# Banded attention of a transformer layer: weighted values of odd steps placed before the next transpositions, and the first two score steps placed inside the last token tile

## The chip, the cores and the metric

The kernel runs on one core of one Trainium2 chip. The metric is the device time of one execution in microseconds (us), as the median of several runs.

## The reference

One layer of a diffusion backbone: 1024 latent tokens and 256 context tokens of width 1024, all in float32. After a modulated RMSNorm, one input projection feeds two groups of eight heads. One group is full attention (latent queries against all 1280 keys); the other is banded attention with sink logits and two key/value heads shared by four query heads each. This is the banded part, whose order the change touches:

```python
def swa_latent(q, k, v, k_ctx, v_ctx, sink):
    """Each latent query attends to latent keys within +-WINDOW (banded blocks),
    all context keys, and a per-head sink logit, in one softmax."""
...
    s_band = jnp.einsum('bnqhgd,bnkhd->bnhgqk', qb, kband, preferred_element_type=jnp.float32) * SWA_SCALE
    s_band = jnp.where(valid[None, :, None, None], s_band, NEG_INF)
    s_ctx = jnp.einsum('bnqhgd,bkhd->bnhgqk', qb, k_ctx, preferred_element_type=jnp.float32) * SWA_SCALE
...
    p = jax.nn.softmax(jnp.concatenate([s_band, s_ctx, s_sink], axis=-1), axis=-1)
...
    out = (jnp.einsum('bnhgqk,bnkhd->bnqhgd', p_band, vband)
           + jnp.einsum('bnhgqk,bkhd->bnqhgd', p_ctx, v_ctx))
    return out.reshape(B, S, SWA_HEADS * SWA_HD)
```

The heads' outputs are concatenated and go through an output projection and a gated residual, then a squared-ReLU MLP with a gated residual. Blocks are 128 queries, the window is 128, so a block sees three key tiles of 128 and two context tiles (two and two for the first and the last block).

## The kernel before, in words

The program is hand-ordered: each engine (PE = TensorE, ACT = ScalarE, DVE = VectorE, POOL = GpSimd, SP = the engine that issues the DMAs) has one list of instructions, written phase by phase, and semaphores tie the lists together. Every product of float32 numbers is made of two or three passes over a rounded high part and a low part ("splitting"): ACT copies a transposed tile out of PSUM as the high part (`hi_fill`), DVE subtracts it from the same tile for the low part (`lo_fill`), and only then is the PSUM bank free.

**Token phase.** Ten tiles of 128 tokens (t = 0, 1 context, 2 to 9 latent). For each tile PE does the input projection and two up-projections, ACT and DVE norm the results, PE transposes them (`fill` of the kinds s, sk for the banded queries and keys, k0, k1, q0, q1 for full attention), ACT and DVE split them, and SP spills the results to scratch in HBM (`spill`). Those six transpositions of a tile run between the projections of the next tile; those of the last tile, number 9, come alone, with nothing between them. When the last tile's projection is over, SP reloads the banded keys, queries and values from scratch (`sync_early`; what belongs to the last tile only in `sync_last`).

**Attention phase.** Steps s = 0 to 31 are banded: key head kv, query block blk and a pair of query heads; two steps (an even and the following odd one) make a unit u, whose values are summed into one PSUM bank. Steps 32 to 95 are the full heads. In a wide step (blk 1 to 6) a query head has five key tiles, in a narrow one (blk 0 and 7: steps 0, 1, 14 to 17, 30, 31) four. Step s does:

- PE `band_scores(s)`: scores of two heads into PSUM. Even steps take the columns 0 to 1279, odd steps 1280 to 2559 of five banks, so both use the middle bank; its part waits for the first exponential of step s-1 (`shared_read`). Between the heads PE does `third_fill(s-2)`, the transposition of the fifth tiles of step s-2.
- DVE `maximum(s)`: the row maxima, and the shift made of maximum and sink.
- ACT `band_exp`: two exponentials, one for each head; the second one releases `exped`.
- PE `fill(s,0)`, `fill(s,1)`: four transpositions each, issued after the scores of step s+1. They wait for `exped`, and a fill waits until the fill before the last one is emptied by DVE, as there are two banks for them.
- ACT `hi_fill`, DVE `lo_fill`: the high and low parts of the transposed probabilities.
- PE `values(u, half)`: a product of the probabilities of one of the unit's steps (half 0 the even, half 1 the odd) with the values.
- ACT `low(u)` copies the lower rows of the sum to SBUF, DVE `out(u)` adds the upper rows.

Everything about order is in the loops of `tensor`, `scalar` and `vector`. Before, PE's loop ends each step with the values of an earlier unit, after the fills:

```python
            if s and s != SUM_AT:
                fill(s - 1, 0)
                fill(s - 1, 1)
            if s >= 3:
                values((s - 3) // 2, 0 if s % 2 else 1)
```

Of the kernel before, what the change touches and what calls it, by code (L numbers as in the profile page):

```python
# [104 lines left out]
def token_phase(nc, A, scr, Z, att):  # L105
# [175 lines left out]
    def sync():  # L281
# [24 lines left out]
        def spill(t):  # L306
# [62 lines left out]
        for i in range(NT + 1):  # L369
            if 2 <= i < NT - 2:  # L370
                next_x(i)
            if i == NT:
                sp.wait_ge(z_ready, z_at(NT - 1) + 3)
                sp.wait_ge(vs_spilled, 16 * (NT - 1))
                sp.wait_ge(s_spilled, 16 * (NB - 1))
                sp.wait_ge(sk_spilled, 32 * (NT - 1))
                att.sync_early()
# [106 lines left out]
    def scalar():  # L484
# [135 lines left out]
        for i in range(NT + 1):  # L620
# [24 lines left out]
            if i:  # L645
                hi_fill("k0", i - 1)
                hi_fill("k1", i - 1)
                if lat(i - 1):
                    hi_fill("q0", i - 1)
                    hi_fill("q1", i - 1)  # L650
# [17 lines left out]
    def vector():  # L668
# [168 lines left out]
        for i in range(NT + 1):  # L837
# [15 lines left out]
            if i:  # L853
                if lat(i - 1):
                    lo_fill("s", i - 1)
                lo_fill("sk", i - 1)
            if i < NT:
# [6 lines left out]
            if i:  # L864
                lo_fill("k0", i - 1)
                lo_fill("k1", i - 1)
                if lat(i - 1):
# [14 lines left out]
    def tensor():  # L882
# [92 lines left out]
        for i in range(NT + 1):  # L975
# [37 lines left out]
            else:  # L1013
                for kind in ("s", "sk", "k0", "k1", "q0", "q1"):
                    fill(kind, i - 1)

    def tensor_over():

        pe.wait_ge(z_copied, z_at(NT - 1) + 3)
        pe.wait_ge(q_scaled, NB)  # L1020
        pe.wait_ge(k_scaled, NT)
        pe.wait_ge(v_low, NT)
# [7 lines left out]
def attention_phase(nc, A, scr, Z, tok, prep, me):  # L1030
# [152 lines left out]

    def sync_early():

        def load_k(kv):
            sp.dma_start(kb[:, kv, :, 0:CTX].bitcast(F32),
                         scr["sk"][kv, :, :, 0:CTX].rearrange("i p c -> p i c")).then_inc(k_loaded[kv], 16)
            sp.dma_start(kb[:, kv, :, CTX:KALL - P].bitcast(F32),
                         scr["sk"][kv, :, :, CTX + P:CTX + SEQ].rearrange("i p c -> p i c")).then_inc(k_loaded[kv], 16)  # L1190

        def load_q(i, n=2):
            sp.dma_start(qs[:, 2 * i:2 * i + n, :].bitcast(F32),
                         scr["sq"][NCT + 2 * i:NCT + 2 * i + n].rearrange("a p c -> p a c")).then_inc(q_loaded[i], 16)

        load_k(0)
        load_q(0)
# [80 lines left out]

    def tensor():
        MM = nc.tensor.matmul  # L1280

        def score(s, hh, chunk):
            kv, blk, pair = place(s)
            a, t, n, first, _ = chunk
# [907 lines left out]
```

## Time and profile before

| | us |
|---|---|
| time, median of 3 runs (1480.78 to 1483.22) | 1483.09 |
| the profiled execution's own time | 1481.2 |
| its span, first to last instruction | 1479.4 |
| PE busy | 1403.5 (95%) |
| DVE busy | 838.1 (57%) |
| ACT busy | 611.8 (41%) |
| POOL busy | 389.0 (26%) |
| token phase, last projection product of PE ends | 244.9 |
| banded steps, first score product to first transposition of step 31 | 258.9 to 391.7 |
| full heads | to about 665 |

The span is almost all PE time: a shortening or lengthening counts where PE has nothing to do. The two stretches with PE idle that the change touches are the end of the token phase (from 244.9 us) and the banded steps (259 to 392 us). The mean granted clock of TensorE over the span is 0.989 of full speed.

### The profile page before, as it was taken

How to read it: one execution, taken by the hardware profiler on the slowest of the kernel's cores; microseconds unless marked ns; L12 is line 12 of the kernel's file. 1: busy time of each engine (PE TensorE's matmuls, PEld its weight loads, DVE VectorE, ACT ScalarE, POOL GpSimd, SP SyncE). 2: the span in 40 equal slices, each digit the busy share in tenths (PEclk: the TensorE clock that was granted, in tenths of full speed). 3: DMA queues.
4: the chain of work that ended last, by engine and by line, in shares of the span. 5: the costliest groups of instructions: out<-in, count | busy, mean ns of one | idle time of the engine just before them, and what ended most of it. 6: DMA issues, size and time to landing. Idle time of an engine off the chain costs nothing.

```text
span 1479.4 us, 19175 instructions
## 1 busy us (share of the span) xinstructions
PE 1403.5 (95%) x7467; PEld 1182.9 (80%) x7467; DVE 838.1 (57%) x1143; ACT 611.8 (41%) x1194; POOL 389.0 (26%) x270
## 2 busy tenths in 40 slices
PE   3699997999999999999989999999999999999998
PEld 0488886888788998988877888888888888888887
DVE  1677786788887877775775335252343524344332
ACT  2456655777777777972223122040211303021120
POOL 4345654000099991401002111020110201011010
PEclk9989998999999999999999999999999999999999
DMA  9456657910156546201122111020201102021013
GB/s 331 145 155 171 177 148 232 288 25 1 35 179 204 181 124 181 67 1 58 41 72 88 43 57 58 28 85 0 85 28 57 57 27 86 0 70 43 30 42 114
DMA packets 123348, 141.03 MB, mean 95 GB/s; under 512 B 10225, under 2 KB 105217, under 8 KB 120465
## 3 DMA queue, kind: packets, MB, share of 16 engines
q1 hardware_dynamic: 122768, 140.08, 30.7%
q8 instruction: 44, 0.72, 0.2%
q14 instruction: 24, 0.19, 0.0%
q0 software_dynamic: 512, 0.04, 0.0%
HBM read 108.37 MB, written 31.74 MB: 95 GB/s over the span
## 4 chain that ended last, share of the span: by engine, by line
PE 72%; DVE 12%; ACT 10%; DMA 3%; issue 2%; SPq 1%; POOL 0%; DVEq 0%; ACTq 0%
PE f_ps L2012 23%; PE f_ps L2005 22%; PE a_ps L1334 7%; PE a_ps L1350 5%; PE a_ps L1378 4%; ACT s_pr L1435 3%; PE t_ps L923 2%; PE o_ps L1685 2%; DMA t_wm<-in_w_mod 2%; ACT s_pT L1429 2%; PE t_ps L912 2%; DVE s_nmx L1511 1%; PE t_ps L935 1%; ACT l_pr L1443 1%; DVE l_nb L1516 1%
## 5 line engine op out<-in xcount | busy, mean ns | idle before, releaser
L2012 PE MATMUL f_ps<-f_w,f_aT 128*128 128x512 f32 x1536 | 351.8, 390 | 0.7
L2012 PEld LDWEIGHTS f_ps<-f_w,f_aT 128*128 128x128 f32 x1536 | 287.9, 188 | 63.3 <-DVE mix L1988 3.6
L2005 PE MATMUL f_ps<-h,f_w 128*128 128x512 f32 x1440 | 327.8, 390 | 0.5 <-DVE f_w L1863 0.5
L2005 PEld LDWEIGHTS f_ps<-h,f_w 128*128 128x128 f32 x1440 | 270.4, 188 | 56.8 <-DVE f_w L1863 0.9
L1915 POOL TENSOR_TENSOR f_w2r<-f_w2r,f_g 128x1024 f32<-128x1024 f32 x32 | 80.2, 2505 | 612.6 <-DMA f_w2r<-in_w_mlp 612.6
L1988 DVE TENSOR_TENSOR mix<-mix,f_ps 128x512 f32<-128x512 f32 x112 | 72.0, 684 | 205.8 <-PE f_ps L2012 205.2
L1969 DVE TENSOR_TENSOR f_a<-f_r 128x1024 f32<-128x1024 f32 x32 | 59.1, 1846 | 184.0 <-ACT f_r L1945 184.0
L1932 ACT ACTIVATE f_w<-f_w2r 128x1024 fp32r<-128x1024 f32 x32 | 33.7, 1054 | 292.1 <-PE f_ps L2012 285.0
L1522 DVE TENSOR_TENSOR l_pT<-a_ps,l_pT 128x512 fp32r<-128x512 f32 (+1 forms) x192 | 109.0, 594 | 53.0 <-ACT l_pT L1429 53.0
L1334 PE MATMUL a_ps<-l_k,l_q 96*128 96x512 f32 (+1 forms) x576 | 136.5, 366 | 0.5 <-DVE l_mo L1543 0.5
L923 PE MATMUL t_ps<-w_in,t_h 128*128 128x416 f32 (+2 forms) x624 | 127.6, 351 | 1.5 <-DVE t_h L711 1.5
L1945 ACT ACTIVATE f_r<-f_ps 128x1024 f32<-128x1024 f32 x32 | 32.9, 1029 | 228.8 <-PE f_ps L2005 220.1
L1429 ACT ACTIVATE l_pT<-a_ps 128x512 fp32r<-128x512 f32 (+1 forms) x192 | 95.1, 525 | 39.2 <-PE a_ps L1350 38.9
L923 PEld LDWEIGHTS t_ps<-w_in,t_h 128*128 128x128 f32 x624 | 102.1, 189 | 7.8 <-issue 1.7
L1443 ACT ACTIVATE l_pr<-a_ps,l_nb 128x256 f32<-128x256 f32 (+1 forms) x128 | 100.4, 789 | 13.9 <-DVE l_nb L1516 11.6
L1334 PEld LDWEIGHTS a_ps<-l_k,l_q 96*128 96x128 f32 x576 | 95.5, 189 | 12.4 <-DVE l_mo L1543 0.7
L1516 DVE TENSOR_REDUCE l_nb<-a_ps 128x1 f32<-128x1280 f32 x64 | 94.9, 1482 | 3.9 <-PE a_ps L1334 3.4
L1350 PE MATMUL a_ps<-ident,l_pr 128*128 128x128 f32 x640 | 94.3, 276 | 2.4 <-DVE l_pT L1522 1.5
L1378 PE MATMUL a_ps<-l_pT,l_v 128*128 128x256 f32 x640 | 91.4, 290 | 1.1 <-DVE mix L1536 0.6
L1685 PE MATMUL o_ps<-o_w,o_mT 128*128 128x512 f32 x384 | 89.4, 392 | 2.6 <-DVE o_mT L1670 2.6
L1350 PEld LDWEIGHTS a_ps<-ident,l_pr 128*128 128x128 f32 x640 | 73.5, 141 | 18.1 <-DVE l_pT L1522 8.1
L1685 PEld LDWEIGHTS o_ps<-o_w,o_mT 128*128 128x128 f32 x384 | 71.5, 188 | 18.4 <-DVE o_mT L1670 3.8
(202 smaller groups left out, 1882.5 us busy)
## 6 DMA issues: line engine op xcount, KB each, us to landing
l_wg<-in_w_mod SPq DMA_DIRECT2D x8, 2048.0 KB, 8.0
f_w1r<-in_w_mlp SPq DMA_DIRECT2D x32, 512.0 KB, 4.1
f_w2r<-in_w_mlp SPq DMA_DIRECT2D x32, 512.0 KB, 4.6
t_wm<-in_w_mod SPq DMA_DIRECT2D x8, 1024.0 KB, 8.7
scratch_k<-t_kT SPq DMA_DIRECT2D x20, 384.0 KB, 4.5
l_k<-scratch_k SPq DMA_DIRECT2D x8, 960.0 KB, 11.6
scratch_q<-t_qT SPq DMA_DIRECT2D x16, 384.0 KB, 4.8
l_q<-scratch_q SPq DMA_DIRECT2D x8, 768.0 KB, 7.7
```

The costliest lines, as they stand in the source:

```text
L923: ins = MM(ps[:, ZB + n % 2, 0:w], hT[a][:, k, :], w_in[x][:, k, ZC[c]], start=(k == 0 and i == 0), stop=(k == KC - 1 and i == 2))
L1334: last = MM(fps[:, a0:a0 + hi - lo], qT[b][:, a, qt * P:(qt + 1) * P], kT[b][:, w, lo:hi], start=(i == 0), stop=(i == 2))
L1350: last = nc.tensor.transpose(ps[:, TB + n % 2, c * P:(c + 1) * P], x, ident[:, :])
L1378: last = MM(ps[:, OB, 0:2 * P], vm[h % 2][:, t, :], flat(l_pT[half][:, u % 2, t, :, :]), start=(half == 0 and t == 0), stop=(half == 1 and ...
L1429: nc.scalar.activation(hi_lo(s, k)[0], turned(s, k), ACT.Copy).then_inc(hi_ready, 1)
L1443: nc.scalar.activation(l_pr[:, odd, lo:hi], fps[:, a0 + lo:a0 + hi], ACT.Exp, bias=nb[:, odd:odd + 1], accum_out=l_sums[:, i, m % NB, m // ...
L1516: V.tensor_reduce(nb[:, s % 2:s % 2 + 1], fps[:, (s % 2) * KALL:(s % 2 + 1) * KALL], AX.X, ALU.max, negate=True).then_inc(shift_ready, 1)
L1522: V.tensor_tensor(lo, turned(s, k), hi.bitcast(F32), ALU.subtract).then_inc(emptied, 1)
L1685: last = nc.tensor.matmul(ps[:, YB[t % 2] + half, :], mT[:, t % 2, a, k, :], w_out[w][:, k, half * BANK:(half + 1) * BANK], start=(k == 0 ...
L1915: nc.gpsimd.tensor_tensor(w2r[:, :], w2r[:, :], g2[:, :], ALU.mult).then_inc(w2_gated, 1)
L2005: last = nc.tensor.matmul(ps[:, b + half, :], w1[:, slot, w, k, :], h2[x][:, k, half * BANK:(half + 1) * BANK], start=(k == 0 and i == 0), ...
L2012: last = nc.tensor.matmul(ps[:, DB[t % 2] + half, :], aT[x][:, f, t * P:(t + 1) * P], w2[w][:, f, half * BANK:(half + 1) * BANK], start=(f ...
```

## The change

Two edits. First, steps 0 and 1 of the banded attention (scores on PE, maxima on DVE, and the exponentials of step 0 on ACT) move from after the six transpositions of token tile 9 to between them, and the reloads that they need (first keys, first queries) move ahead of the spills of tile 8's queries. Secondly, in the banded steps the second half of a unit's values moves from after an even step's fills to between the scores and the fills of the next odd step, the first half moves one step later, and `low` and `out` move from even steps to odd steps; the fifth tile's high part is then always copied after both exponentials.

```diff
@@ spill(t) of SP, between the spills of k and q
+            if t == NT - 2:
+                sp.wait_ge(z_ready, z_at(NT - 1) + 3)
+                sp.wait_ge(s_spilled, 16 * (NB - 1))
+                sp.wait_ge(sk_spilled, 32 * (NT - 1))
+                att.sync_first()
...
@@ token phase, tensor(), last turn
-                for kind in ("s", "sk", "k0", "k1", "q0", "q1"):
-                    fill(kind, i - 1)
+                fill("s", i - 1)
+                fill("sk", i - 1)
+                pe.wait_ge(z_copied, z_at(NT - 1) + 3)
+                att.first_scores(0)
+                fill("k0", i - 1)
+                fill("k1", i - 1)
+                pe.wait_ge(q_scaled, NB)
+                pe.wait_ge(k_scaled, NT)
+                pe.wait_ge(v_low, NT)
+                att.first_scores(1)
+                fill("q0", i - 1)
+                fill("q1", i - 1)
...
+    def sync_first():
         load_k(0)
         load_q(0)
...
@@ attention phase, tensor()
-            if s < W:
-                band_scores(s)
-            elif s < S:
+            if 2 <= s < W:
+                band_scores(s, third_fill)
+            elif W <= s < S:
                 full_scores(s)
-            else:
+            elif s == S:
                 third_fill(s - 2)
+            if 5 <= s <= W + 1 and s % 2:
+                values((s - 5) // 2, 1)
             if s and s != SUM_AT:
                 fill(s - 1, 0)
                 fill(s - 1, 1)
-            if s >= 3:
+            if 4 <= s <= W and s % 2 == 0:
+                values((s - 4) // 2, 0)
+            if s > W:
                 values((s - 3) // 2, 0 if s % 2 else 1)
...
+    def first_exp():
+        band_exp(0, 1, shared_read)
+        band_exp(0, 0, exped)
...
@@ attention phase, scalar()
-            if s < W:
+            if 1 <= s < W:
                 band_exp(s, 1 - s % 2, shared_read)
-                if s % 2 == 0:
-                    if s >= 4:
-                        low((s - 4) // 2)
-                    if s:
-                        third_hi(s - 1)
+                if s % 2 == 1 and s >= 5:
+                    low((s - 5) // 2)
                 band_exp(s, s % 2, exped)
-                if s % 2 == 1:
-                    third_hi(s - 1)
...
@@ attention phase, vector()
-            if s <= W:
-                if s % 2 == 0 and s >= 4:
-                    out((s - 4) // 2)
-                if s and nfill[s - 1] == 3:
-                    lo_fill(s - 1, 2)
-            else:
+            if 5 <= s <= W + 1 and s % 2:
+                out((s - 5) // 2)
+            if s and nfill[s - 1] == 3:
                 lo_fill(s - 1, 2)
```

Here is PE's order in the middle of the wide steps before the change. The products into a_ps from s_k and s_q are scores, those from edger add the band's mask, those from ident and s_pr are transpositions (x8: two fills, x2: the third), and those from s_pT and s_v are values.

```order
L1350 MATMUL a_ps<-ident,s_pr 128x128 x8
L1373 MATMUL a_ps<-s_pT_137,s_v 128x512 x5
L1288 MATMUL a_ps<-s_k,s_q 128x256 x4
...
L1288 MATMUL a_ps<-s_k,s_q 128x256 x2
L1350 MATMUL a_ps<-ident,s_pr 128x128 x8
L1373 MATMUL a_ps<-s_pT_138,s_v 128x512 x5
```

And the same place after the change, beginning with the fills of an odd step.

```order
L1372 MATMUL a_ps<-ident,s_pr 128x128 x8
L1395 MATMUL a_ps<-s_pT_137,s_v 128x512 x5
L1303 MATMUL a_ps<-s_k,s_q 128x128 x2
...
L1303 MATMUL a_ps<-s_k,s_q 128x256 x2
L1395 MATMUL a_ps<-s_pT_138,s_v 128x512 x5
L1372 MATMUL a_ps<-ident,s_pr 128x128 x8
```

Five products with values stood behind each group of eight transpositions; now the two groups of five stand one on either side of the scores of an odd step, and behind the transpositions of an even step the scores follow at once.

ACT's order over two wide steps before (an even step begins where L1455, the copy `low`, is between the two exponentials L1435; L1429 is `hi_fill`, with 128x256 the fifth tiles'):

```order
L1429 ACTIVATE s_pT_137<-a_ps 128x4x128 x2
L1435 ACTIVATE s_pr,s_sums<-a_ps,s_shift 128x640
L1455 ACTIVATE a_ot<-a_ps 64x512
L1429 ACTIVATE s_pT_137<-a_ps 128x256
L1435 ACTIVATE s_pr,s_sums<-a_ps,s_shift 128x640
L1429 ACTIVATE s_pT_137<-a_ps 128x4x128 x2
L1435 ACTIVATE s_pr,s_sums<-a_ps,s_shift 128x640 x2
L1429 ACTIVATE s_pT_137<-a_ps 128x256
```

After the change, where the step with the copy, now L1484, is an odd one:

```order
L1465 ACTIVATE s_pT_137<-a_ps 128x4x128 x2
L1455 ACTIVATE s_pr,s_sums<-a_ps,s_shift 128x640
L1484 ACTIVATE a_ot<-a_ps 64x512
L1455 ACTIVATE s_pr,s_sums<-a_ps,s_shift 128x640
L1465 ACTIVATE s_pT_137<-a_ps 128x256
L1465 ACTIVATE s_pT_137<-a_ps 128x4x128 x2
L1455 ACTIVATE s_pr,s_sums<-a_ps,s_shift 128x640 x2
L1465 ACTIVATE s_pT_137<-a_ps 128x256
```

The copy of the sum's lower rows went from even to odd steps, and the fifth tiles' copy went from between the two exponentials of the even step to behind them.

At the end of the token phase PE's order after the change is this (t_sn, t_kn and t_qn are the last tile's rows for banded heads, full keys and full queries; before, the three lines from ident stood together, ahead of all scores):

```order
L920 MATMUL t_ps<-ident,t_sn 128x128 x6
L1303 MATMUL a_ps<-s_k,s_q 128x256 x4
L1306 MATMUL a_ps<-edger,identr 128x128
L1303 MATMUL a_ps<-s_k,s_q 128x256 x4
L1306 MATMUL a_ps<-edger,identr 128x128
L920 MATMUL t_ps<-ident,t_kn 96x128 x8
L1303 MATMUL a_ps<-s_k,s_q 128x256 x4
...
L920 MATMUL t_ps<-ident,t_qn 96x128 x8
L1372 MATMUL a_ps<-ident,s_pr 128x128 x8
```

Both score steps moved ahead of transpositions that were in front of them.

## Rows read from the trace of the kernel before

**Rows 1.** Chain that ended last, one pair of wide steps: start us, us, what

```profile
369.36 0.59 ACT a_ot L1455
...
371.19 0.67 PE a_ps L1350 x4
...
373.03 1.55 ACT s_pr L1435 x4
374.59 0.39 ACT s_pT L1429
375.00 0.43 DVE s_pT L1522
375.43 1.43 DVE s_nmx L1511
...
377.99 0.59 ACT a_ot L1455
```

**Rows 2.** Timeline of PE, wide steps: start us, us, line, operands, count, idle before

```profile
307.19 0.64 PE L1288 MATMUL a_ps<-s_k,s_q 128*128 128x256 f32 x4
...
309.06 1.03 PE L1350 MATMUL a_ps<-ident,s_pr 128*128 128x128 f32 x8
309.85 1.40 PE L1373 MATMUL a_ps<-s_pT,s_v 128*128 128x512 f32 x5
311.09 0.34 PE L1288 MATMUL a_ps<-s_k,s_q 128*128 128x128 f32 x2
...
336.81 1.09 PE L1350 MATMUL a_ps<-ident,s_pr 128*128 128x128 f32 x8 [0.74 <-ACT s_pr L1435]
```

**Rows 3.** Timeline of ACT, an even wide step and its successor's first exponential

```profile
334.34 0.80 ACT L1435 ACTIVATE s_pr<-a_ps,s_shift 128x640 f32<-128x640 f32 x1 [0.20 <-DVE s_shift L1514]
...
335.25 0.59 ACT L1455 ACTIVATE a_ot<-a_ps 64x512 f32<-64x512 f32 x1
335.87 0.80 ACT L1435 ACTIVATE s_pr<-a_ps,s_shift 128x640 f32<-128x640 f32 x1
...
338.53 0.80 ACT L1435 ACTIVATE s_pr<-a_ps,s_shift 128x640 f32<-128x640 f32 x1
```

**Rows 4.** Waits between engines, 258 to 390 us: total us, times, longest

```profile
PEld a_ps L1350 <- DVE s_pT L1522: 0.6, 2, 0.3
```

**Rows 5.** Timeline of PE, narrow steps

```profile
323.82 0.63 PE L1288 MATMUL a_ps<-s_k,s_q 128*128 128x256 f32 x4
...
324.95 1.09 PE L1350 MATMUL a_ps<-ident,s_pr 128*128 128x128 f32 x8
```

**Rows 6.** Timeline of ACT, second exponentials of step 3 and of step 31

```profile
273.22 0.80 ACT L1435 ACTIVATE s_pr<-a_ps,s_shift 128x640 f32<-128x640 f32 x1
...
390.21 0.70 ACT L1435 ACTIVATE s_pr<-a_ps,s_shift 128x512 f32<-128x512 f32 x1
```

**Rows 7.** Timeline of PE from the last token tile's transpositions to step 0's

```profile
248.57 1.44 PE L912 MATMUL t_ps<-ident,t_sn 128*128 128x128 f32 x6 [3.67 <-DVE t_sn L762]
...
258.88 1.19 PE L1288 MATMUL a_ps<-s_k,s_q 128*128 128x256 f32 x4 [1.81 <-DVE t_qT L729]
...
264.23 1.10 PE L1350 MATMUL a_ps<-ident,s_pr 128*128 128x128 f32 x8 [1.26 <-ACT s_pr L1435]
```

**Rows 8.** Engines from 252 to 256 us: busy us (count), granted PEclk, DMA share, GB/s

```profile
252.00:256.00 4.00, 2.79 (x12) 2.13 (x13) 2.15 (x4) 1.36 (x2) 0.36 (x1) 0.50 1.06 376
```

**Rows 9.** Timeline of SP's queue, the spills of token tile 8's queries

```profile
242.08 0.97 SPq L326 DMA_DIRECT2D scratch_q<-t_qT  x2
```

**Rows 10.** DMA issued at 246.0 us: KB, us to landing

```profile
s_q<-scratch_sq SPq DMA_DIRECT2D x1, 1024.0 KB, 8.5
```

**Rows 11.** Timeline of ACT, an early load of an activation table

```profile
14.14 0.19 ACT L487 ACTIVATION_READ_ACCUMULATOR t_junk<-t_x 128x1 f32 x1
14.34 1.28 ACT L610 ACT_TABLE_LOAD   x1
15.63 0.20 ACT L610 ACTIVATE t_stx<-t_stx 128x2 f32<-128x2 f32 x1
```

More of the change, by code:

```diff
@@ new lines, in attention_phase, with score @@
+    MM = nc.tensor.matmul
+    def score(s, hh, chunk):
+        kv, blk, pair = place(s)
+        a, t, n, first, _ = chunk
+        q = qs[:, blk, (kv * GRP + 2 * pair + hh) * P:(kv * GRP + 2 * pair + hh + 1) * P]
+        cut = first is not None and (first == 0 or first + n == 3)
+        for i in range(2):
+            ins = MM(fps[:, a:a + n * P], q, kb[:, kv, i, t * P:(t + n) * P], start=(i == 0), stop=(i == 1 and not cut))
+        if cut:
+            d0, d1 = (0, 1) if first == 0 and n < 3 else (2 - first, 3 - first) if first and n < 3 else (0, 3)
+            ins = MM(fps[:, a + d0 * P:a + d1 * P], identr[:, :], edger[:, (first + d0) * P:(first + d1) * P],
+                     start=False, stop=True)
+        return ins
@@ new lines, in band_scores @@
+    def band_scores(s, third=None):
+        kv, blk, pair = place(s)
+        if pair == 0:
+            if blk == 0:
+                pe.wait_ge(k_loaded[kv], 32)
+            if kv == 0 and blk % 2 == 0:
+                pe.wait_ge(q_loaded[blk // 2], 16)
+            if kv == 0 and blk == NB - 2:
+                pe.wait_ge(last_loaded, 64)
+        if s >= 2:
+            pe.wait_ge(exped, s - 1)
+        todo = [(hh, c) for hh in ((0, 1) if s % 2 == 0 else (1, 0)) for c in chunks(s, hh)]
+        for i, (hh, c) in enumerate(todo):
+            if i and hh != todo[i - 1][0] and s >= 2:
+                third(s - 2)
+            if not c[4]:
+                ins = score(s, hh, c)
+        for hh, c in todo:
+            if c[4]:
+                if s:
+                    pe.wait_ge(shared_read, s)
+                ins = score(s, hh, c)
+        ins.then_inc(scored, 1)
@@ L1424, in scalar_consts, with band_exp @@
         nc.scalar.activation(edger[:, :], edge[:, :], ACT.Copy).then_inc(rounded, 1)
+    def band_exp(s, hh, done):
+        kv, blk, pair = place(s)
+        w, h = width(s), kv * GRP + 2 * pair + hh
+        act.wait_ge(shift_ready, s + 1)
+        nc.scalar.activation(s_pr[:, s % 2, hh, 0:w], fps[:, at(s, hh):at(s, hh) + w], ACT.Exp,
+                             bias=shift[:, blk, h:h + 1], accum_out=sums[:, blk, h:h + 1]).then_inc(done, 1)
+    def first_exp():
+        band_exp(0, 1, shared_read)
+        band_exp(0, 0, exped)
     def scalar():
@@ L1429, in hi_fill @@
             nc.scalar.activation(hi_lo(s, k)[0], turned(s, k), ACT.Copy).then_inc(hi_ready, 1)
-        def band_exp(s, hh, done):
-            kv, blk, pair = place(s)
-            w, h = width(s), kv * GRP + 2 * pair + hh
-            act.wait_ge(shift_ready, s + 1)
-            nc.scalar.activation(s_pr[:, s % 2, hh, 0:w], fps[:, at(s, hh):at(s, hh) + w], ACT.Exp,
-                                 bias=shift[:, blk, h:h + 1], accum_out=sums[:, blk, h:h + 1]).then_inc(done, 1)
         def full_exp(s):
```

112 lines of the change are left out of this document (41 added, 71 removed).

## The prediction

> **What bounds the kernel now.** I read the page first: TensorE is busy for 95% of the span, so the change can only act where TensorE waits. Then the chain of waits over the banded steps, then the timelines of TensorE, ScalarE and VectorE side by side, and last the end of the token phase.
>
> In the wide steps the chain repeats every pair of steps, from one copy of a sum's lower rows to the next: 377.99 - 369.36 = 8.63 us [rows 1]. It goes over all three engines: second exponential of the even step, four transpositions (0.67), two high parts, two exponentials of the odd step (1.55), the fifth tiles' high part (0.39) and low part (0.43), the maximum of the next even step (1.43), its first exponential, the copy. TensorE isn't the limit: it stands 0.74 us at the even step's transpositions, because the second exponential is not done [rows 2]. What it needs itself for one step is 0.79 for eight transpositions (309.06 to 309.85), 1.24 for values (309.85 to 311.09) and 1.87 for scores with the third fill (307.19 to 309.06), which is 3.90, or 7.80 for a pair [rows 2]. So 0.83 us of each pair is slack on TensorE, and the question is what the new order does with it.
>
> At the end of the token phase TensorE stands 3.67 us before the last tile's first transpositions, and 1.81 before the first scores [rows 7]. Its granted clock there is 0.50, the level of 1.2 GHz [rows 8].
>
> **The pair of wide steps, after.** I follow TensorE's list from the start of an odd step's transpositions, taken as 0; that is 0.06 after the end of the second exponential (in the trace 335.87 to 336.81 is 0.94 from that exponential's start to the transpositions [rows 2, 3]).
>
> - First four transpositions: to 0.42. The next four need the bank of the fifth tiles' fill. That is now emptied after both exponentials in every step: high part 0.39, low part 0.43 [rows 1], so at about 0.84; the last four end at 1.27. The trace has such a wait only twice, 0.6 us in all [rows 4], because before there the transpositions come late or the fifth tiles early. Bounds of this stall: 0 (done at 0.79 as now) and 0.48. I take 0.48, as nothing else delays the transpositions at this place.
> - First half of a unit's values, 1.24: 2.51. Scores of the next odd step with the third fill, 1.87: 4.38. Their inputs are there: the first exponential of the even step starts at about 0.39 + 0.43 + 1.43 + 0.4 = 2.6, the second is over at 4.2 [rows 1].
> - Second half of the values, 1.24: 5.62. Only now come the even step's transpositions, 1.4 us after their input is ready. Before, they started at once.
> - From there the way back to 0: transpositions to first exponential 338.53 - 336.81 = 1.72, first exponential to copy 0.91, copy to second exponential 0.62, that to the next transpositions 0.94 [rows 2, 3]. Sum 4.19, so the pair takes 9.81 us.
>
> TensorE meanwhile has transpositions and scores, 0.79 + 1.87, and then waits for 1.5 us, since it has no values left there. So the change moves 1.24 us of work from a place where ScalarE was busy anyway to a place ahead of what ScalarE waits for, and the copy, 0.62, stays between the same two exponentials on which TensorE waits. The even step's exponentials pass one another without the copy, and this gain is lost since TensorE isn't free for them. A pair goes from 8.63 to 9.81, by 1.18. With no stall for the fifth tiles it is 9.33, by 0.70.
>
> **All banded steps.** From the end of the exponentials of step 3 (273.22 + 0.87 = 274.1) to those of step 31 (390.21 + 0.79 = 391.0) before takes 116.9 us [rows 3, 6]. After, by the same sum: eight pairs that are wide throughout, 78.5. Two wide ones whose values have four tiles, so 0.25 less for each half, 9.31 each (steps 3 to 5 and 19 to 21): 18.6. Steps 17 to 19 have no fifth tiles behind them and four-tile values: 0.85 + 0.99 + 1.71 + 0.99 + 4.19 = 8.7. Narrow scores take 1.13 (323.82 to 324.95 [rows 5]), some 1.35 with a third fill, and exponentials of 512 columns 0.1 less each: steps 13 to 15 and 29 to 31 9.1 each, 15 to 17 8.4. Together 132.4, which is 15.5 more.
>
> **The switch to the full heads.** At step 33 both halves now meet: the last half of unit 14 is placed before the fills of step 32, and behind these fills unit 15's first half waits for that unit's `out`. `low` and `out` of unit 14 can begin only behind these transpositions and their copies: 1.84 (371.19 to 373.03 [rows 1]) + 0.62 + about 0.85 for `out`, of which 0.79 is TensorE's own transpositions: a stall of 2.5. Since now a short wait may stand there too, I take 2.4 more; bounds 1 and 2.6. From step 34 on the order is what it was, and the full heads pass the delay on: TensorE is their bound.
>
> **The start.** The reloads are issued in the place of two query spills of 384 KB each, which take 0.97 from 242.08 [rows 9], or a little sooner, and no longer have these 768 KB before them. The queries for step 0 were issued at 246.0 and landed 8.5 later, at 254.5 [rows 10]. At the mean 376 GB/s of the stretch [rows 8] 768 KB are 2 us, and the issue is over 1 us earlier; I put the landing at 251.5, bounds 251 and 254.5. Then TensorE does, at half clock, step 0's scores 2.2 (twice the 1.19 of four products [rows 7], overlap off), key transpositions 2.1, step 1's scores 2.2, query transpositions 2.1 (six took 1.44 [rows 7]), then ScalarE's copy and VectorE's low part of the last of them 1.4: 261.5 to 262, where the transpositions of step 0 can start. Before it was 264.23 [rows 7], so 2.2 to 2.7 less; I take 2.2, with 0 (the loads land as late as now) and 5 (the clock back to its full level during this work) as bounds.
>
> The moved exponentials bring the load of their table with them. In the trace such a load stands between two instructions with nothing else around it: accumulator read to 14.33, load 14.34 to 15.62, next instruction 15.63 [rows 11]. It costs 1.28, and after the change it lies beside TensorE's scores of step 1, with about 1 us to spare. The Trainium skill, ScalarE: Activation LUTs, "What ACT_TABLE_LOAD costs", states 1283 ns for the load and some 1380 ns of draining on top. By the page's 2.66 the queries' copies would start 1.4 later, the start would bring 0.8 in place of 2.2, and the time would be 1.4 higher; the trace's row shows no drain, so the sum goes by the row.
>
> **Sum.** -2.2 + 15.5 + 2.4 = +15.7 us on the profiled execution's 1481.2 (its span 1479.4 and 1.8 around it): 1496.9. The median of before is 1483.09, 1.9 above that execution, within the scatter of the runs. I predict 1497, slower by about 1%. What a measurement of this kernel can tell from no change is 0.2%, or 3 us.
>
> **The rivals.**
>
> *Faster.* The moved values fill just the 0.74 that TensorE now waits [rows 2], and the pair goes to TensorE's own 7.80, or 8.03 with a quarter of a microsecond of waits left. For 14 pairs that is 8.5 to 11.5 us, with the start about 1470. For it speaks that the gap is real and lies right at the new place. Against it: the values take 1.24, not 0.74, and what stands behind the gap is the input of ScalarE's longest stretch, 4.19 until the next release of TensorE [rows 2, 3]. It decides from the point where the five terms between the releases (1.27, 1.24, 1.87, 1.24 and 4.19) are together below 8.63; they are 1.18 above. The Trainium skill, Perfetto Trace Analysis, "Optimization Strategy", says that a kernel with several regimes may gain by interleaving them; by it the start alone would pull the time down, to 1479. The start does that by 2.2 in my sum as well.
>
> *No stall for the fifth tiles.* If the low part is ready in time, ten pairs lose 0.48 less: 1492. For it: only two such waits now [rows 4].
>
> *The start brings nothing.* If the first queries land at 254.5 as now, the transpositions of token tile 9 stand behind the waiting scores, and their delay eats the gain: 1499; with the loads later still, 1501.
>
> *No change.* The band's delay would have to be absorbed by the full heads. These wait for TensorE alone, so I see no place for it.
>
> **How the numbers follow.** My forecast, stall and start near the values taken: 0.55. No stall: 0.18. Start brings nothing: 0.10. Faster: 0.09. No difference: 0.04. Slower for less, 3 to 8 us, from smaller parts of all of these: 0.04. The range from 1488 (no stall and a start that brings 5) to 1502 (nothing from the start, and 2.5 for waits that I don't see) holds the first three, 0.83. Slower by over 0.2% 0.87, within 0.2% 0.04, faster 0.09.
>
> **What would show it.** In the changed kernel's timeline of TensorE the even step's transpositions follow the values without a wait, and the wait is before the odd step's, some 1.5 us. Two copies of lower rows lie 9.8 us apart in wide steps; 9.3 says that there is no stall for the fifth tiles. VectorE's low part appears as a releaser of transpositions ten times or more. At step 33 TensorE waits about 2.5 for `out`. Step 0's transpositions start near 262, and 100% clock comes back near that time. The prediction is wrong if the even step's transpositions wait for an exponential as now, which would make the moved values free.

## The result, and the profile after the change

The changed kernel takes 1495.0 us (median of four runs, 1494.37 to 1498.08) against 1482.87 for the kernel before; the ratio is 1.0088, 95% interval 1.0075 to 1.010. I had said 1497.0, range 1488 to 1502. The profiled execution has a span of 1492.6, 13.2 more than before. Read at fixed points of the two traces, that is: last projection of keys and values 0.5 earlier (nothing of the change is ahead of it), from there to the second exponential of step 3 another 2.8 less, steps 3 to 31 13.8 more, the switch to the full heads 2.5 more, and 0.2 in the rest.

Page of the changed kernel, busy time of each engine:

```profile
PE 1408.1 (94%) x7467; PEld 1184.2 (79%) x7467; DVE 839.7 (56%) x1143; ACT 611.9 (41%) x1194; POOL 389.3 (26%) x270
```

The timeline of TensorE over one pair of wide steps answers to [rows 2]. L1372 are transpositions, L1395 values, L1303 scores. (A fence shows single rows; "..." stands for rows between them.)

```profile
354.61 1.39 PE L1372 MATMUL a_ps<-ident,s_pr 128*128 128x128 f32 x8 [0.86 <-ACT s_pr L1455]
355.75 1.40 PE L1395 MATMUL a_ps<-s_pT,s_v 128*128 128x512 f32 x5
356.99 0.34 PE L1303 MATMUL a_ps<-s_k,s_q 128*128 128x128 f32 x2
...
358.86 1.32 PE L1395 MATMUL a_ps<-s_pT,s_v 128*128 128x512 f32 x5
360.02 1.04 PE L1372 MATMUL a_ps<-ident,s_pr 128*128 128x128 f32 x8
360.81 0.72 PE L1303 MATMUL a_ps<-s_k,s_q 128*128 128x256 f32 x4
...
362.09 0.44 PE L1372 MATMUL a_ps<-ident,s_pr 128*128 128x128 f32 x2 [0.17 <-DVE s_pT L1550]
...
364.16 1.39 PE L1372 MATMUL a_ps<-ident,s_pr 128*128 128x128 f32 x8 [0.86 <-ACT s_pr L1455]
```

A pair is 364.16 - 354.61 = 9.55, in the forecast's terms 1.14 (first transpositions with the stall) + 1.24 + 1.87 + 1.16 + 4.14. At 360.02 the even step's transpositions follow the values without a wait. Before they waited, and the wait in a steady wide pair, the one of [rows 1], is 0.60; the 0.74 of [rows 2] belongs to the pair behind the narrow steps, which is 8.21 long and not 8.63. The kernel before:

```profile
371.19 1.09 PE L1350 MATMUL a_ps<-ident,s_pr 128*128 128x128 f32 x8 [0.60 <-ACT s_pr L1435]
```

In the changed kernel the transpositions' own work and the scores behind them are 2.66, so 1.48 of the last 4.14 is idle: 0.86 ahead of the odd step's transpositions, 0.17 at the third fill, the rest in small gaps.

The chain of waits over the same pair answers to [rows 1]: start, us, what.

```profile
353.05 0.59 ACT a_ot L1484
353.67 0.89 ACT s_pr L1455 x2
354.56 0.28 ACT s_pT L1465
354.86 0.43 DVE s_pT L1550
355.30 0.04 issue
355.34 0.66 PE a_ps L1372 x4
356.00 1.16 PE a_ps L1395 x5
...
359.02 1.16 PE a_ps L1395 x5
360.18 0.45 PE a_ps L1372 x4
...
362.60 0.59 ACT a_ot L1484
```

Before, TensorE had 0.67 of the chain in a pair; now both halves of the values and the scores are on it. The waits between the engines from 258 to 400 us, with [rows 4] for the kernel before (total, times, longest), show the low part as a releaser of transpositions (the 24 waits include those of the third fills, of which the pair above has one):

```profile
PE a_ps L1372 <- ACT s_pr L1455: 12.9, 14, 1.8
PEld a_ps L1372 <- DVE s_pT L1550: 8.1, 24, 0.7
```

The end of the token phase on TensorE answers to [rows 7], and three rows of ScalarE there to [rows 11]:

```profile
250.51 1.20 PE L1303 MATMUL a_ps<-s_k,s_q 128*128 128x256 f32 x4 [1.61 <-DMA s_q<-scratch_sq]
...
256.22 1.04 PE L920 MATMUL t_ps<-ident,t_qn 128*96 128x128 f32 x8
259.91 1.97 PE L1372 MATMUL a_ps<-ident,s_pr 128*128 128x128 f32 x8 [2.65 <-DVE t_qT L733]
```

```profile
255.32 1.28 ACT L1455 ACT_TABLE_LOAD   x1
256.62 0.69 ACT L1455 ACTIVATE s_pr<-a_ps,s_shift 128x512 f32<-128x512 f32 x1
...
257.96 1.07 ACT L541 ACTIVATE t_qT<-t_ps 96x512 fp32r<-96x512 f32 x2
```

SP's queue now has the reload of the first queries where [rows 9] had the spills, and it lands 7.9 after its issue (KB, us to landing), so at 250.4; compare [rows 10]:

```profile
242.51 0.47 SPq L1205 DMA_DIRECT2D s_q<-scratch_sq  x1
243.03 1.27 SPq L331 DMA_DIRECT2D scratch_q<-t_qT  x2
```

```profile
s_q<-scratch_sq SPq DMA_DIRECT2D x1, 1024.0 KB, 7.9
```

Windows, with the granted clock behind the engines' busy time, answer to [rows 8]:

```profile
252.00:256.00 4.00, 4.00 (x21) 3.93 (x21) 2.96 (x5) 2.04 (x3) 0.00 (x0) 0.51 1.07 375
256.00:258.00 2.00, 1.26 (x12) 1.01 (x10) 1.47 (x3) 1.99 (x6) 0.00 (x0) 1.00 1.03 414
...
260.00:262.00 2.00, 2.00 (x10) 2.00 (x11) 0.31 (x1) 0.68 (x2) 0.00 (x0) 0.50 1.03 396
...
300.00:330.00 30.00, 25.47 (x166) 22.37 (x165) 23.29 (x39) 21.46 (x49) 0.00 (x0) 0.96 0.01 3
330.00:360.00 30.00, 26.87 (x177) 23.55 (x176) 21.71 (x35) 19.68 (x45) 0.00 (x0) 0.98 0.00 1
```

The full clock is back at 256, then TensorE stands idle for 2.65 and is at the 1.2 GHz level again for the next transpositions. Between 300 and 360 us the clock also falls once, which it did not do before (1.00 in both stretches): TensorE is idle for 1.77 ahead of the transpositions at 326.96, in the narrow steps, the granted clock is down to 0.50 at 328 and back at 331.

Last, the switch at step 33: TensorE waits 2.48 for `out` of unit 14.

```profile
406.60 1.04 PE L1372 MATMUL a_ps<-ident,l_pr 128*128 128x128 f32 x8
410.11 1.15 PE L1395 MATMUL a_ps<-s_pT,s_v 128*128 128x512 f32 x4 [2.48 <-DVE mix L1558]
```

### The profile page after: what moved, and what is told of

It is laid out like the page before. It is cut to its first block, busy times and chain, and to the rows that moved or that the text cites. A ratio compares the mean times of both kernels' runs of the same rounds, so it can differ in the third digit from the quotient of the medians.

```text
span 1492.6 us, 19174 instructions
## 1 busy us (share of the span) xinstructions
PE 1408.1 (94%) x7467; PEld 1184.2 (79%) x7467; DVE 839.7 (56%) x1143; ACT 611.9 (41%) x1194; POOL 389.3 (26%) x270
## 4 chain that ended last, share of the span: by engine, by line
PE 76%; DVE 11%; ACT 8%; DMA 3%; issue 2%; SPq 1%; DVEq 0%; ACTq 0%
PE f_ps L2038 23%; PE f_ps L2031 22%; PE a_ps L1356 7%; PE a_ps L1372 6%; PE a_ps L1400 4%; PE t_ps L931 3%; PE a_ps L1395 2%; PE o_ps L1711 2%; DMA t_wm<-in_w_mod 2%; ACT s_pr L1455 2%; PE t_ps L920 2%; PE a_ps L1303 1%; ACT s_pT L1465 1%; PE t_ps L943 1%; PE f_ps L1912 1%
## 5 line engine op out<-in xcount | busy, mean ns | idle before, releaser
L1372 PE MATMUL a_ps<-ident,l_pr 128*128 128x128 f32 x640 | 93.9, 275 | 2.2 <-DVE l_pT L1550 1.3
L1372 PEld LDWEIGHTS a_ps<-ident,l_pr 128*128 128x128 f32 x640 | 73.7, 141 | 17.3 <-DVE l_pT L1550 7.0
```

Source lines behind the costliest of these rows:

```text
L1372: last = nc.tensor.transpose(ps[:, TB + n % 2, c * P:(c + 1) * P], x, ident[:, :])
```

## The experiments

Ratios are to the kernel before, on the same chip, with the 95% interval. A wide pair is the distance of two copies of a sum's lower rows in an undisturbed stretch. All code is written against the changed kernel. "PE step s" means TensorE's list between the scores of s and those of s + 1; the transpositions in it are those of step s - 1.

**The two parts of the change, alone.** The start with the old order of the banded steps, and the new order with the old start.

> The change's start alone (reloads, first two scores, maxima and exponentials of step 0 inside the last token tile), with the banded steps in the order of before. My theory, that the start's gain and the band's loss add up: step 0's transpositions start near 261 (before 264.23), nothing of it is lost later since the first steps wait for what the start brings, and the time is 3 us below before, about 1480 (ratio 0.998); the odd wide pair stays at 8.63. Rival: the start's gain is an accident of the run (TensorE was already 0.5 us earlier at 242.84, ahead of all that was changed), or it is eaten by the clock that falls again at 260 us: ratio 0.9995 to 1.0005.

> The change's order of the banded steps alone, with the start of before. My theory: wide pair 9.55 as in the changed kernel, band +13.8, switch +2.5, so 16 us above before, about 1499 (ratio 1.011). Rival: band and start act on one another (the dip of the clock to 0.96 between 300 and 330 us in the changed kernel comes from the early start): without the early start there is no dip, and the time is 1.0 to 1.5 us less, about 1497.5.

Start alone: 1480.09, ratio 0.9979 (0.997 to 0.9987), wide pair 8.63. Order alone: 1499.61, ratio 1.0115 (1.0099 to 1.013), pair 9.55. By the ratios -3.1 and +17.1, together +14.0; the whole change is +13.0 by its ratio (12.1 by the medians), and the intervals overlap. The parts add up within the intervals. The dip of the clock is in the order-only trace too (a pair of 9.95 there), so it belongs to the order and not to the early start; the rival falls.

**The moved half of the values behind the transpositions again.**

```diff
+            if s and s != SUM_AT:
+                fill(s - 1, 0)
+                fill(s - 1, 1)
             if 5 <= s <= W + 1 and s % 2:
                 values((s - 5) // 2, 1)
-            if s and s != SUM_AT:
-                fill(s - 1, 0)
-                fill(s - 1, 1)
```

> The changed kernel with one thing put back: in odd banded steps the second half of the values stands behind the transpositions again, not ahead of them. The copy of the lower rows and out stay in odd steps, the fifth tiles' high part stays behind both exponentials. My theory, that the place of the 1.24 us of values ahead of the transpositions is what costs: transpositions follow the scores, the wait before odd transpositions falls, and the wide pair goes from 9.55 to 8.7 to 9.0 (what is over 8.63 is the late fifth tiles); the band is then some 3 us above before in place of 13.8, the time 1484 to 1487 with the switch. Rival: the copy in odd steps or the late fifth tiles carry the loss, the values are free: time stays at 1494 to 1496, pair 9.4 to 9.6.

1504.85, ratio 1.0146 (1.0129 to 1.0162), pair 10.05: slower still, and both theories missed. ScalarE's timeline names the cause:

```profile
366.73 1.09 ACT L1465 ACTIVATE s_pT<-a_ps 128x512 fp32r<-128x512 f32 x2 [2.36 <-PE a_ps L1395]
```

The buffer of turned weights is two units deep. Since the change finishes a unit one step later, the first high parts of an even step go into the buffer that the moved half still reads, and ScalarE waits for those values. So the order of the change cannot keep the half behind the transpositions as it stands: the later unit and the half ahead of the transpositions belong together. The next run takes away what makes ScalarE wait. It rests on what the code of `values` does: half 0 multiplies the high parts of both steps of the unit, half 1 the low parts of both (the operand is `s_pT[half][:, u % 2, i, :, :]`); a half is not the work of one step, as the list in "The kernel before, in words" has it. So high parts wait for the first and low parts for the second; the order is the one above.

```diff
+                if half == 0:
+                    last.then_inc(half_done, 1)
...
-                    act.wait_ge(out_ready, (s - 1) // 2 - 1)
+                    act.wait_ge(half_done if s <= W else out_ready, (s - 1) // 2 - 1)
...
+            if 5 <= s <= W and s % 2:
+                dve.wait_ge(out_ready, (s - 1) // 2 - 1)
             if s:
                 lo_fill(s - 1, 0)
```

> Transpositions first in odd steps as in the experiment with values behind, but ScalarE's copies into a unit's buffer wait only for the half of the values that reads them (the high parts; VectorE's low parts wait for the second half). There ScalarE waited 2.1 to 2.4 us per pair on the values behind the transpositions. My theory, that this wait for the buffer is all that made that order dear: pair 8.7 to 9.0, time 1483 to 1488. Rival: with the fifth tiles late and the copy in odd steps a pair stays at 9.5 or more whatever the place of the values: 1494 or more.

1486.98, ratio 1.0027 (1.0016 to 1.0038), pair 8.79. With copy, `out` and fifth tiles as in the changed kernel, the place of one half (with the waits that it needs) is worth 9.55 - 8.79 = 0.76 a pair. The 1.24 of work costs 0.76, because in this order TensorE still waits 0.47 at that place:

```profile
348.98 1.39 PE L1373 MATMUL a_ps<-ident,s_pr 128*128 128x128 f32 x8 [0.47 <-ACT s_pr L1461]
350.13 1.39 PE L1397 MATMUL a_ps<-s_pT,s_v 128*128 128x512 f32 x5
```

The 0.16 that is left over 8.63 goes with the rest (late fifth tiles, copy in odd steps); I have not split it.

**The copy ahead of the high parts.**

```diff
@@ scalar(), top of step s
+            if 5 <= s <= W + 1 and s % 2:
+                low((s - 5) // 2)
             if s:
...
                 band_exp(s, 1 - s % 2, shared_read)
-                if s % 2 == 1 and s >= 5:
-                    low((s - 5) // 2)
                 band_exp(s, s % 2, exped)
...
```

> The changed kernel with one thing moved: in odd banded steps the copy of the sum's lower rows (0.62) stands ahead of the step's first high parts, not between the two exponentials. Its input, the second half of the values, is ready there, and ScalarE waits at this place for TensorE's first four transpositions. My theory, that the copy lies on the way from the even step's transpositions to the odd step's (4.14 of the pair's 9.55): the whole 0.62 comes off, pair 8.9 to 9.0, ratio to before 1.002 to 1.004 (some 1486 to 1489). Rival: another engine takes its place (the maximum or the products that TensorE still does), pair 9.2 or more, 1490 or more.

1486.31, ratio 1.0022 (1.0013 to 1.0031), pair 8.92. The copy lies beside TensorE's transpositions, and the high parts follow it at once:

```profile
353.80 0.60 ACT L1484 ACTIVATE a_ot<-a_ps 64x512 f32<-64x512 f32 x1 [1.36 <-PE a_ps L1395]
354.42 1.09 ACT L1465 ACTIVATE s_pT<-a_ps 128x512 fp32r<-128x512 f32 x2
```

9.55 - 0.62 = 8.93 was the sum. The copy had lain on the path in full, though it lay on the path before as well [rows 1]; what the change brought is a place for it that costs nothing, and did not use it. This gain and the one of the half waits overlap: 0.63 + 0.76 is more than the 0.92 between 8.63 and 9.55. Both shorten the way to the same transpositions, and what the two bring together no run shows.

**The fifth tiles, in two steps.** First their high part between the exponentials of even steps, as before the change:

> The changed kernel with one thing put back: in even steps the fifth tiles' high part is copied between the two exponentials again. It takes away the stall of TensorE's last four transpositions of odd steps on VectorE's low part (0.35 per pair by the changed kernel's trace); the second exponential that it delays by 0.39 is not waited for, since TensorE still does values then. My theory: pair 9.55 to 9.2 in ten wide pairs, 1495.0 - 3.5 = 1491.5 (ratio to before 1.006). Rival: the stall is given back at the next wait, since the transpositions' second copy was not what ScalarE waited for: 1494 to 1496.

1497.05, ratio 1.0084 (1.0069 to 1.0099), pair 9.55: no difference. The stall is still there (the eight transpositions behind the wait take 1.39, at 357.14 as at 354.61 in the changed kernel), because I had moved the wrong tile. The transpositions that stall are those behind an odd step's exponentials, and their second bank is emptied by the low part that is made in the odd step. So once more, with that one:

```diff
+                if s % 2:
+                    third_hi(s - 1)
                 band_exp(s, s % 2, exped)
-                third_hi(s - 1)
+                if s % 2 == 0:
+                    third_hi(s - 1)
```

> The changed kernel with the fifth tiles' high part of odd steps copied before the second exponential (behind the copy of the lower rows), where the run before moved that of even steps, which nothing waited for. The transpositions that stall (0.35, from 354.61 to 355.75 in the changed kernel's trace) are those behind an odd step's exponentials, and it is this low part that empties their bank. Moving it delays the second exponential by 0.39 and lets the low part run beside it. My theory, that the stall lies on the path of the pair: its 0.35 comes off and the 0.39 is added, pair 9.5 to 9.6, transpositions 0.8 apart from the values again and not 1.14, time 1494 to 1497. Rival: the stall is slack and only the 0.39 counts: pair 9.9 or more, time 1498 or more.

1494.76, ratio 1.0088 (1.0075 to 1.0102), pair 9.53. TensorE's row:

```profile
364.64 1.09 PE L1372 MATMUL a_ps<-ident,s_pr 128*128 128x128 f32 x8 [1.14 <-ACT s_pr L1455]
365.49 0.70 PE L1395 MATMUL a_ps<-s_pT,s_v 128*128 128x512 f32 x2
```

The transpositions start 0.27 later against the copy (1.83 behind 362.81, before 1.56 behind 362.60) and the values follow them after 0.85 in place of 1.14. The stall was on the path; moving the fifth tiles trades it for the same time elsewhere.

**The switch.** Both halves of unit 14 and its `out` in step 32.

> The changed kernel with one thing put back: the second half of unit 14's values, its copy and its out stand in step 32 again, not in step 33. My theory: TensorE's wait of 2.48 us for out at 410.11 goes, and all of it is gained since the full heads are bound by TensorE: 1495.0 - 2.5 = 1492.5 (ratio to before 1.0065). Rival: the values' 1.24 us ahead of step 33's scores delays its maximum and exponentials, and the wait comes back at step 33's or 34's transpositions: 1494 to 1495.

1491.71, ratio 1.006 (1.0046 to 1.0075), 3.3 below the changed kernel's median. In the trace the wait of 2.48 is gone:

```profile
404.02 1.09 PE L1372 MATMUL a_ps<-ident,s_pr 128*128 128x128 f32 x8 [0.81 <-ACT s_pr L1457]
...
412.77 1.05 PE L1372 MATMUL a_ps<-ident,l_pr 128*128 128x128 f32 x8
```

From step 31's transpositions to step 33's it is 8.75 (404.02 to 412.77) in place of 11.46 (401.61 to 413.07), so 2.7. Up to the last values of the full heads 0.25 of it comes back: 271.23 (404.02 to 675.25) in place of 273.69 (401.61 to 675.30), so 2.46 is kept. The rest of the 3.3 is within the scatter of the runs.

**Two orders that failed.** The copy behind both exponentials, `out` behind the next even step's low parts; and the same with seven and three products.

```diff
@@ tensor(), the first of the two; its waits are those of the half waits
-            if 5 <= s <= W + 1 and s % 2:
-                values((s - 5) // 2, 1)
             if s and s != SUM_AT:
                 fill(s - 1, 0)
                 fill(s - 1, 1)
+            if 5 <= s < W and s % 2:
+                values((s - 5) // 2, 1)
             if 4 <= s <= W and s % 2 == 0:
                 values((s - 4) // 2, 0)
...
@@ vector()
                 lo_fill(s - 1, 1)
-            if 5 <= s <= W + 1 and s % 2:
-                out((s - 5) // 2)
+            if 6 <= s < W and s % 2 == 0:
+                out((s - 6) // 2)
...
```

> As the experiment with the half waits, and the copy of the lower rows (0.62) goes behind both exponentials of the odd step, into the time in which TensorE transposes; out goes behind the low parts of the next even step; unit 14 is finished in step 32. My theory, that ScalarE's chain bounds such an order: a pair loses 0.5 to 0.6 against the one with half waits (8.2 to 8.4), and the switch costs nothing: 1473 to 1478. Rival: TensorE's own work (7.80) and the late fifth tiles bound it, the copy's place is worth at most 0.2 per pair: 1480 to 1484.

> As the experiment with the copy behind, with the ten products of a unit's values split seven to three: seven behind an odd step's transpositions, three behind an even step's. What stands ahead of the transpositions that ScalarE waits for falls by 0.5 us of TensorE's work. My theory: 0.1 to 0.3 less per pair than with five and five, 1470 to 1476. Rival: TensorE waits there anyway, and the place of two products is worth nothing: within 0.1% of the other.

1528.48, ratio 1.0298 (1.0276 to 1.0319), and 1533.07, ratio 1.0329 (1.0314 to 1.0343). My mistake: a unit's first half stands behind the odd step's transpositions, and I had `out` of the unit before it finished only after ScalarE had copied these very transpositions. TensorE in the first of the two:

```profile
352.99 1.04 PE L1373 MATMUL a_ps<-ident,s_pr 128*128 128x128 f32 x8
356.98 2.05 PE L1397 MATMUL a_ps<-s_pT,s_v 128*128 128x512 f32 x4 [2.95 <-DVE mix L1564]
358.82 0.52 PE L1304 MATMUL a_ps<-s_k,s_q 128*128 128x128 f32 x2
```

and its windows:

```profile
330.00:360.00 30.00, 21.62 (x111) 19.28 (x110) 15.52 (x27) 14.25 (x33) 0.00 (x0) 0.77 0.00 1
360.00:390.00 30.00, 24.10 (x121) 22.35 (x121) 14.85 (x25) 13.44 (x30) 0.00 (x0) 0.73 0.00 1
```

With a wait of 3 us per pair the granted clock was lower too, 0.77 and 0.73: four products in 1.84 (356.98 to 358.82) where the changed kernel takes 0.99 (410.11 to 411.10). Both came out far above what was expected (1473 to 1484 and 1470 to 1476), and they say nothing on their own questions, the place of the copy and the split.

**A third order.** The start of the change, both halves of the values in the even PE step, the copy behind its exponentials, `out` between the next step's low parts.

```diff
@@ tensor()
-            if 5 <= s <= W + 1 and s % 2:
-                values((s - 5) // 2, 1)
+            if 4 <= s <= W and s % 2 == 0:
+                values((s - 4) // 2, 0)
             if s and s != SUM_AT:
                 fill(s - 1, 0)
                 fill(s - 1, 1)
             if 4 <= s <= W and s % 2 == 0:
-                values((s - 4) // 2, 0)
+                values((s - 4) // 2, 1)
...
@@ scalar()
                 band_exp(s, 1 - s % 2, shared_read)
-                if s % 2 == 1 and s >= 5:
-                    low((s - 5) // 2)
                 band_exp(s, s % 2, exped)
                 third_hi(s - 1)
+                if s % 2 == 0 and s >= 4:
+                    low((s - 4) // 2)
...
@@ vector()
                 lo_fill(s - 1, 0)
+                if 5 <= s < W and s % 2:
+                    out((s - 5) // 2)
                 lo_fill(s - 1, 1)
-            if 5 <= s <= W + 1 and s % 2:
-                out((s - 5) // 2)
...
```

> The start of the change, and a third order of the banded steps: both halves of a unit's values in its even step, the first ahead of that step's transpositions, the second behind them; the copy behind both exponentials of the even step, so that it lies in TensorE's next transpositions; out in the next odd step between the two low parts. So the values stand ahead of the odd step's products' transpositions, for which ScalarE has time (a maximum of 1.43 and the fifth tiles come first), not ahead of the even step's. By the same sum as in the prediction a pair is bound by TensorE: 0.79 + 1.87 + 0.4 for the wait for the first exponential and the third fill, 1.24, 0.79, 1.24, 1.87 = 8.2; time 1475 (1472 to 1478), ratio to before 0.993 to 0.997. Rival: out comes too late for the values, or the late fifth tiles cost what they cost in the half-wait order (0.16): pair 8.6 or more, 1480 or more, not below the start alone.

1479.08, ratio 0.9972 (0.9961 to 0.9983), pair 8.63 to 8.66: the rival's pair, and 4 us above the 1475 of my theory. TensorE's transpositions follow the values in both steps, but it waits at the third fill for a low part, which stands in VectorE's queue behind the fifth tiles' low part and the maximum:

```profile
352.42 0.44 PE L1372 MATMUL a_ps<-ident,s_pr 128*128 128x128 f32 x2 [0.64 <-DVE s_pT L1548]
```

Against the start alone the pairs give nothing; the switch to the full heads takes 1.15 less there (7.80 in place of 8.95 between two copies), while the intervals of the two ratios overlap. The last run adds one instruction to it:

```diff
+    def first_table():
+        nc.scalar.activation(spare[:, :], sink[:, 0:1], ACT.Exp)
...
+            if i == NT:
+                att.first_table()
             if i:
                 hi_fill("k0", i - 1)
```

> The third order, and one instruction more: an exponential of one column into a tile that nothing reads, ahead of the last tile's two copies of keys, so that the table of exponentials is loaded while ScalarE waits there for TensorE (3.04 us in the trace of the third order, from 251.7 to 254.73). In that trace load, exponentials of step 0 and copies of queries stand back to back on ScalarE (256.29 to 259.99), then VectorE's low parts, and TensorE waits 3.13 for them. My theory, that ScalarE's queue, not the reloads, now sets the start: the table's 1.28 comes off, step 0's transpositions start 15.8 after the last projection of keys and values (17.1 now), and the time is 1.2 less, some 1478. Rival: the exponentials would then wait for step 0's maximum (shift ready at 255.29) and the copies of queries for their transpositions (257.7 at half clock), so at most 0.4 comes off.

1476.87, ratio 0.9958 (0.9944 to 0.9971), the fastest of all, though its interval overlaps that of the third order alone; what the one instruction does is read from the traces. The table is loaded in ScalarE's idle time and TensorE's wait falls from 3.13 to 1.83:

```profile
250.34 1.28 ACT L1462 ACT_TABLE_LOAD   x1
251.63 0.20 ACT L1462 ACTIVATE l_spare<-sink 128x1 f32<-128x1 f32 x1
253.90 0.68 ACT L539 ACTIVATE t_kT<-t_ps,t_gqk 96x512 fp32r<-96x512 f32 x1 [2.07 <-PE t_ps L922]
```

The same row of TensorE without the instruction, and with it:

```profile
260.88 1.09 PE L1372 MATMUL a_ps<-ident,s_pr 128*128 128x128 f32 x8 [3.13 <-DVE t_qT L733]
258.81 1.09 PE L1375 MATMUL a_ps<-ident,s_pr 128*128 128x128 f32 x8 [1.83 <-DVE t_qT L735]
```

Step 0's transpositions start 16.07 after the last projection (242.74 to 258.81) in place of 17.12 (243.76 to 260.88): 1.05 of the 1.28.

## Why the prediction came out, step by step

**The wide pair: right in kind, 0.26 too dear.** Said 9.81, measured 9.55. Transpositions after the values without a wait: yes. TensorE idle about 1.5 before the next release: 1.48, though only 0.86 of it as one wait ahead of the odd step's transpositions. That the place of the moved half ahead of the transpositions costs is shown by the half waits (0.76 of the 0.92); that the copy stays on the path, as the forecast says, by the copy ahead of the high parts (0.63 of the same 0.92).

**The stall for the fifth tiles: there, but mis-sized.** I had the first transpositions at 1.27 with the stall; they take 1.14, since the low part is ready 0.69 after they start, not 0.84 (354.61 to 355.30). Of the 0.26 this is 0.13; second values 1.16 for 1.24 and the way back 4.14 for 4.19 are the rest. The stall is 0.35 where I took 0.48, and the second run on the fifth tiles shows it on the path. The reason, that nothing else delays the transpositions at this place, held.

**All banded steps: +13.8 for +15.5.** Eight wide pairs at 0.26 less give 2.1. The five pairs with narrow steps or values of four tiles, other than the one with the clock's fall, were 0.2 too dear each, 1.0 together (9.08 and 9.09 for 9.31, 8.93 and 8.92 for 9.1, 8.52 for 8.7, between second exponentials). Against it stands what no row of before could show: the clock's fall. In the changed kernel the pair from 325.51 to 335.44 takes 9.93; where the fall comes one pair earlier, as in the run with the switch early, the same pair takes 8.36 and the one ahead of it 10.50 in place of 8.93. It costs 1.6, once. I took the clock at its full level throughout, and this step was wrong, hidden by the other error: without the fall the banded steps would have taken some 12 more than before and the kernel some 1493. That the forecast came within 2 us of the median is in part luck; that it is inside the range is not.

**The switch: right.** Said 2.4 with a wait of 2.5; 2.5, and the wait 2.48.

**The start: -2.8 for -2.2, with two errors that cancel in part.** I had step 0's transpositions 2.2 to 2.7 earlier. Counted from the last projection they start 3.8 earlier, 17.07 behind it (242.84 to 259.91) in place of 20.89 (243.34 to 264.23). The queries landed at 250.4, not 251.5, and the transpositions of queries ran at full clock already (1.04 for eight; I had 2.1 at half). What set the end was ScalarE's row of table load, exponentials and copies, from 255.32 to 259.03, and behind it VectorE's low parts; I had given the table about 1 us to spare, and it had none. That step was wrong in its reason: the early table shows 1.05 of it on the path. Then 1.0 of the 3.8 was lost again in a second stretch at 1.2 GHz: from step 0's transpositions to the second exponential of step 3 it is 10.02 (259.91 to 269.93) in place of 8.99 (264.23 to 273.22). The run with the odd steps' fifth tiles moved has the same start at the full clock, and takes 5.61 from step 0's transpositions to step 2's second exponential (261.10 to 266.71), where the changed kernel takes 6.66 (259.91 to 266.57). The load itself takes 1.28 and the next instruction starts 0.02 later (255.32 to 256.62), as in [rows 11]; so the Trainium skill, ScalarE: Activation LUTs, "What ACT_TABLE_LOAD costs", with 1380 ns of draining on top, does not describe this trace, and the sum by the row was the better one.

**The rivals.** *Faster*: the gap was filled, as it said, but the terms between the releases come to 9.55 and not below 8.63. *No stall*: refuted. *The start brings nothing*: refuted by the start alone, 0.9979. *No change*: the full heads absorbed 0.3 at most (step 33's transpositions 13.04 later than before, their last values 12.73); the switch experiment shows that they pass on a gain as well, 2.46 of 2.71.

What I missed altogether is the buffer two units deep. It had no part in the sum, since the change's order avoids it, but it is why that order has the half ahead of the transpositions, and my first experiment ran into it.

## What to carry to other kernels

Work moved into a gap is free only if the engine whose result ends the gap is not waiting for what stands behind it: 1.24 us put into a gap of 0.60 cost 0.76 a pair, as the transpositions behind it fed ScalarE's longest stretch. When a consumer is moved by a step, count the buffers between it and the producer, and the waits that guard them, half by half. And when two edits travel together, time each: here the good one (-3.1) was buried under the other (+17.1). With the third order's shorter switch and the table load put into idle time it ended at -6.2 (0.9958).

## What the runs showed of the hardware

The granted clock fell at places where I had not expected it. In the five kernels with wide pairs of 9.53 to 9.55, where TensorE is idle for 1.5 us in every pair, it fell once to the 1.2 GHz level at the narrow steps, between 320 and 336 us (in the changed kernel behind an idle stretch of 1.77, in the run with the switch early behind one of 1.09), and each time the pair took 1.6 more; in the run with pairs of 10.05 it fell at 322. The kernel before and the two kernels with pairs of 8.79 and 8.92 have no fall between 300 and 360 us. But those two have one at the switch, 0.50 from 402 to 404 us, behind waits for `out` of 2.85 and 2.60, where the changed kernel waits 2.48 and keeps its full clock. With 3 us of waiting per pair the mean of a stretch was 0.73.

At the start of the banded steps the full level came back at 256 in the changed kernel and was lost again behind a wait of 2.65. This is not the same in every run of the same code: the start of the change is also in the run with the fifth tiles of odd steps moved, where TensorE waits 3.13 at the same place and the granted clock stays at 1.00 from 256 to 266, and in the start alone, where it waits 3.13, keeps 1.00 to 262 and is at 0.61 and 0.54 behind that. With the early table (a wait of 1.83) and in the third order without it (3.13) it stayed at 1.00. So the length of one wait does not decide it; what does, these runs don't show.
